# The small PE groups of a layer's preparation placed between the halves of the input projection's sections

### What is the reference?

```python
def hybrid_mixer(h_lat, h_ctx, need_ctx, w_in, ...):
    pl = jnp.split(h_lat @ w_in, split_at, axis=-1)
    pc = jnp.split(h_ctx @ w_in, split_at, axis=-1)
    hm_ctx, hm_lat = mlstm_bidirectional(mlstm_prep(pc...), mlstm_prep(pl...))
    ...  # gqa_prep: RMS norm of each head, rope; attention
    ...  # mla_prep: rmsnorm(cq) @ wuq, rmsnorm(ckv) @ wukv, norms, rope; attention
    return concatenate([mlstm_out(hm_lat, pl[3], m_norm), oa_lat, ol_lat]) @ w_out, ...

def moe_swiglu(x, router, wg, wu, wd):
    top_val, top_idx = lax.top_k(xt @ router, 2)
    combine = einsum('nk,nke->ne', softmax(top_val), one_hot(top_idx, 8))
    for e in range(8):
        out = out + combine[:, e:e+1] * ((silu(xt @ wg[e]) * (xt @ wu[e])) @ wd[e])
```

### What does the change do?

`prepare` is gone as a stage. The sections of `w_in` run in a new order (`SECTIONS`), and between the two halves of a section PE does one small group: the latent transposes in W_GQA, the products from the latents in W_OG, the gate transposes in W_Q, the grouped-query transposes in W_K, and the stabiliser transposes, the first decay rows and half of the latent head transposes in W_MV; the other half stands behind it. ScalarE and VectorE have their parts of the preparation between the splits. The small weights and the arrays of the preparation lie in slots of the ring; the quad of the modulation that was in `prepare` joins those in `heads`; `keep_warm` between preparation and heads is left out. In layer 0 the context tiles' grouped-query heads are paired so that two row groups of PE are given work in turns. In the experts the scatter's left operand is a pure one-hot, rounded, and its right one is the expert's rows times their weight, as a high part (ScalarE) and a low part (VectorE), so there are two rounded matmuls in place of one in float32; the weight of each slot comes from two one-column matmuls.

```diff
-ROWS_OF_W = (W_AVCQ, W_CKV, W_OG, W_GQA, W_MV)
+ROWS_OF_W = (W_CKV, W_AVCQ, W_GQA, W_OG, W_MV)
+SECTIONS = (W_AVCQ, W_CKV, W_GQA, W_OG, W_Q, W_K, W_MV)
+LOW_BANKS = (W_CKV, W_OG, W_K)
...
-            groups += [[("A", hs, t)] for hs in ((0, 1), (4, 5), (2, 6), (3, 7), (8, 9))]
+            groups += [[("A", hs, t) for hs in pair] for pair in (((0, 1), (3, 4)), ((2, 6), (5, 7)), ((8, 9),))]
...
-    return a[0] == b[0] == "A" and a[1][0] < 3 and b[1] == (a[1][0] + 3,) and a[2] == b[2] >= 2
+    return a[0] == b[0] == "A" and a[1][0] < 3 and b[1][0] == a[1][0] + 3 and a[2] == b[2]
...
-    return [1]
+    return []
...
-    return [(0, 2), (1, 0)] if layer == 0 else [(1, 2)]
+    return [(0, 1), (0, 2), (1, 0)] if layer == 0 else [(1, 1), (1, 2)]
...
-    return {units[(n + 1) * len(units) // (len(steps) + 1)]: step for n, step in enumerate(steps)}
+    return {units[n * len(units) // len(steps)]: step for n, step in enumerate(steps)}
...
             def project(L):
...
-                for s, w in enumerate(ROWS_OF_W):
-                    rows_product([("proj", L, s, t) for t in range(NT)], range(NT), [columns_for(L, w, t) for t in range(NT)])
+                for w in SECTIONS:
+                    if w in (W_Q, W_K):
+                        c = 0 if w == W_Q else 1
+                        banks = [product(("conv", L, 4 * c + h)) for h in range(4)]
+                        conv_half(L, c, banks, 0)
+                        (turn_gates if w == W_Q else turn_gqa)(L)
+                        conv_half(L, c, banks, 1)
+                        continue
+                    s = ROWS_OF_W.index(w)
+                    banks, columns = [product(("proj", L, s, t)) for t in range(NT)], [columns_for(L, w, t) for t in range(NT)]
+                    if w == SECTIONS[0]:
+                        pe.wait_ge(sem(f"features_{L}a"), 4)
+                    rows_half(banks, range(NT), columns, 0)
+                    if w == SECTIONS[0]:
+                        pe.wait_ge(sem(f"features_{L}a"), 8)
+                    if w == W_GQA:
+                        turn_latents(L)
+                    if w == W_OG:
+                        from_latents(L)
+                    if w == W_MV:
+                        turn_stabilisers(L)
+                        decay_rows(L, 0)
+                        turn_mla(L, range(4))
+                    rows_half(banks, range(NT), columns, 1)
+                turn_mla(L, range(4, 8))
+
...
+            def rows_half(banks, ts, columns, half):
+                w = split_tile()
+                for t, (o, full), cols in zip(ts, banks, columns):
+                    for k in range(4):
+                        mm = three(o[:, cols], features(4 * half + k, slice(t * P, (t + 1) * P)),
+                                   (w[0][:, k, cols], w[1][:, k, cols]), half + k == 0, half + k == 4)
+                    if half:
+                        mm.then_inc(full, 1)
+                if not half:
+                    mm.then_inc(tile_used, 1)
...
+            def turn_latents(L):
                 pe.wait_ge(sem(f"latent_ready{L}"), 1)
...
+            def from_latents(L):
+                for g in range(3):
+                    evacuated(pe, ("mlaT", L, g))
+                pe.wait_ge(sem(f"latent_weights{L}"), 48)
+                CT = prep[L].CT
+                for t in range(NT):
+                    o, full = product(("mlaq", L, t))
+                    for k in range(2):
+                        mm = pe.matmul(o[:, 0:LH * LQK], CT[:, k, t * P:(t + 1) * P], prep[L].wq[k], start=k == 0, stop=k == 1)
+                    mm.then_inc(full, 1)
+                    o, full = product(("mlakv", L, t))
+                    pe.matmul(o[:, :], CT[:, 2, t * P:(t + 1) * P], prep[L].wkv, start=True, stop=True).then_inc(full, 1)
+
...
+            def turn_stabilisers(L):
                 pe.wait_ge(sem(f"stabilisers{L}"), 2)
                 o, full = product(("stab", L))
-                for k, (rows, r) in enumerate(((rows_f, 1), (rows_b, 1), (rows_f, 0), (rows_b, 0))):
+                f, b = prep[L].rows_f, prep[L].rows_b
+                for k, rows in enumerate((f[1], b[1], f[0], b[0])):
...
+            def decay_rows(L, h):
+                if h == 0:
+                    pe.wait_ge(sem(f"select_ready{L}"), 1)
+                for d in range(2):
+                    o, full = product(("C", L, h, d))
+                    pe.matmul(o[:, :], SELECT[0:36, h * P:(h + 1) * P], CS[0:36, d, :], start=True, stop=True).then_inc(full, 1)
+
+            def turn_mla(L, gs):
                 pe.wait_ge(sem(f"mla_ready{L}"), 1)
-                for g in range(8):
+                pe.wait_ge(sem(f"keys_rotated{L}"), NT)
+                for g in gs:
                     o, full = product(("mlaH", L, g))
                     for t in range(NT):
-                        mm = pe.transpose(o[0:LQK, t * P:(t + 1) * P], (QR if g < 4 else KR)[:, t, g % 4, :], ident)
+                        mm = pe.transpose(o[0:LQK, t * P:(t + 1) * P], (prep[L].QR if g < 4 else prep[L].KR)[:, t, g % 4, :], ident)
...
+                def scores(here):
+                    if first_latent in here:
+                        for g in range(8):
+                            evacuated(pe, ("mlaH", L, g))
+                    to = [product(("S", L, units[i])) for i in here]
+                    for x in range(len(units[here[0]][1])):
+                        for i, (o, full) in zip(here, to):
+                            mm = score(o, units[i], x)
+                            if x == len(units[i][1]) - 1:
+                                mm.then_inc(full, 1)
 
...
-                        if not i or not side_by_side(units[i - 1], units[i]):
-                            scores(i)
                         if i + 1 < len(units) and side_by_side(units[i], units[i + 1]):
-                            scores(i + 1)
+                            scores([i, i + 1])
+                        elif not i or not side_by_side(units[i - 1], units[i]):
+                            scores([i])
                         if decay_rows_for(L, units[i]):
...
                 def scatter(i, b, n):
                     o, full = bank_ready(b, n)
                     t, c = i // 2, i % 2
-                    pe.matmul(o[:, :], SMT[:, t, :], YROW[:, 512 * c:512 * (c + 1)], start=True, stop=True).then_inc(full, 1)
+                    pe.matmul(o[:, :], SMT[:, t, :], YH[:, 512 * c:512 * (c + 1)], start=True, stop=False)
+                    pe.matmul(o[:, :], SMT[:, t, :], YL[:, 512 * c:512 * (c + 1)], start=False, stop=True).then_inc(full, 1)
...
                             o, full = bank_ready(*moe_at(p, e, "ST"))
                             for t in range(2):
-                                mm = pe.transpose(o[:, t * P:(t + 1) * P], SM[:, t, :], ident)
+                                pe.transpose(o[:, t * P:(t + 1) * P], GM[:, t, :], ident)
+                            for t in range(2):
+                                mm = pe.matmul(o[:, 2 * P:2 * P + 1], GM[:, t, :], WTOK[:, t, :], start=t == 0, stop=t == 1)
                             mm.then_inc(full, 1)
                     turn(NJ - 1)
...
+                    for t in range(NT):
                         evacuated(act, ("proj", L, ROWS_OF_W.index(w), t))
+
+                split(2)
+                rows_out(W_AVCQ)
+                split(3)
+                split(4)
+                rows_out(W_CKV)
+                both_out(W_CKV)
+                both_out(W_AVCQ)
                 act.activation(SQ[:, :, 0:256], PAVCQ[:, :, 128:384], ACT.Square)
                 act.activation(SQ[:, :, 256:416], PCKV[:, :, :], ACT.Square).then_inc(sem(f"latent_squares{L}"), 1)
+                split(5)
                 sqrt_of(L, "latent", grs[:, 0:12])
-
...
+                    act.activation(here.CT[:, g, :], o[:, :], ACT.Identity, scale=cqG[:, 2 * L + g:2 * L + g + 1] if g < 2 else cqG[:, 4 + L:5 + L])\
+                        .then_inc(free, 1)
+                split(6)
+                rows_out(W_GQA)
+                split(7)
+                both_out(W_GQA)
+                act.wait_ge(sem(f"latent_rotated{L}"), 1)
+                act.activation(SQ[:, :, :], PG[:, :, :], ACT.Square).then_inc(sem(f"gqa_squares{L}"), 1)
+                sqrt_of(L, "gqa", grs[:, 16:48])
+                for t in range(NT):
+                    o, free = take_out(act, ("mlaq", L, t))
+                    act.activation(here.QR[:, t, :, :], o[:, 0:LH * LQK].rearrange("p (h d) -> p h d", h=LH), ACT.Copy).then_inc(free, 1)
+                    o, free = take_out(act, ("mlakv", L, t))
+                    kv = o[:, :].rearrange("p (h d) -> p h d", h=LH)
+                    act.activation(here.KR[:, t, :, 0:64], kv[:, :, 0:64], ACT.Copy)
+                    act.activation(VM[:, t, :, :], kv[:, :, 64:128], ACT.Copy).then_inc(free, 1)
+                split(8)
+                rows_out(W_OG)
                 act.wait_ge(sem(f"gate_negated{L}"), 1)
```

(134 more changed lines are left out.)

439 lines of the change are left out of this document (177 added, 262 removed).

### What does the profiler show before the change?

How to read it: one execution, slowest core, us unless ns; L and a number is a source line. 1 busy time by engine, 2 the same in 40 slices (tenths; PEclk the granted TensorE clock), 3 DMA queues, 4 the chain that set the end, 5 groups by cost and what they waited for, 6 DMA issues and landing times.

```text
span 2261.2 us, 28378 instructions
## 1 busy us (share of the span) xinstructions
PE 2169.4 (96%) x10529; PEld 1732.1 (77%) x10529; DVE 1461.7 (65%) x1659; ACT 1212.0 (54%) x1256; POOL 35.5 (2%) x81
## 2 busy tenths in 40 slices
PE   6999998899999999999988999999999999999997
PEld 3796566688888888696567888878888888878786
DVE  2347465633333343646565888888888888888886
ACT  3252554333222322443464777777777777777774
POOL 1000110000000000000000000000000000000000
PEclk8999899999999999999898999999999999999999
DMA  8234242222233221135223999999999999999994
GB/s 307 87 126 161 102 153 82 94 93 93 93 100 103 93 79 42 60 122 198 75 94 112 338 361 337 366 331 361 337 352 348 348 362 337 371 330 358 336 361 154
DMA packets 246723, 483.63 MB, mean 214 GB/s; under 512 B 7895, under 2 KB 21005, under 8 KB 246653
## 3 DMA queue, kind: packets, MB, share of 16 engines
q1 hardware_dynamic: 245056, 478.84, 59.9%
q10 hardware_dynamic: 972, 2.33, 0.3%
q0 software_dynamic: 624, 1.56, 0.3%
HBM read 481.64 MB, written 1.05 MB: 213 GB/s over the span
## 4 chain that ended last, share of the span: by engine, by line
PE 88%; DVE 5%; ACT 3%; issue 2%; DMA 1%; SPq 0%; POOL 0%; DVEq 0%; ACTq 0%; POOLq 0%
PE bank L827 24%; PE bank L829 24%; PE bank L828 24%; PE bank L1025 2%; PE bank L851 2%; PE bank L1008 2%; DMA ring<-in_mod_w 1%; PE bank L843 1%; PE bank L1154 1%; PE bank L862 1%; PE bank L1182 1%; PE bank L996 1%; PE bank L998 1%; PE bank L1147 1%; PE bank L993 1%
## 5 line engine op out<-in xcount | busy, mean ns | idle before, releaser
L606 DVE TENSOR_TENSOR W2L<-ring,W2H 128x2048 fp32r<-128x2048 f32 x126 | 288.6, 2291 | 119.6 <-ACT W2H L601 119.6
L606 DVE TENSOR_TENSOR W0L<-ring,W0H 128x2048 fp32r<-128x2048 f32 x126 | 288.8, 2292 | 112.4 <-ACT W0H L601 112.4
L606 DVE TENSOR_TENSOR W1L<-ring,W1H 128x2048 fp32r<-128x2048 f32 x126 | 288.5, 2290 | 95.1 <-ACT W1H L601 95.1
L601 ACT ACTIVATE W2H<-ring 128x2048 fp32r<-128x2048 f32 x126 | 241.5, 1917 | 160.4 <-PE bank L829 154.1
L601 ACT ACTIVATE W1H<-ring 128x2048 fp32r<-128x2048 f32 x126 | 241.6, 1918 | 121.4 <-PE bank L829 121.4
L601 ACT ACTIVATE W0H<-ring 128x2048 fp32r<-128x2048 f32 x126 | 241.7, 1918 | 52.3 <-PE bank L829 52.1
L827 PE MATMUL bank<-W1H,TH 128*128 128x512 f32 x560 | 222.3, 397 | 7.4 <-DVE TL L2098 7.4
L827 PE MATMUL bank<-W2H,TH 128*128 128x512 f32 x560 | 225.1, 402 | 0.0
L829 PE MATMUL bank<-W2H,TL 128*128 128x512 f32 x560 | 218.3, 390 | 0.0
L829 PE MATMUL bank<-W1H,TL 128*128 128x512 f32 x560 | 218.2, 390 | 0.0
L828 PE MATMUL bank<-W2L,TH 128*128 128x512 f32 x560 | 218.2, 390 | 0.0
(11 more groups left out here) (331 smaller groups left out, 3916.1 us busy)
## 6 DMA issues: line engine op xcount, KB each, us to landing
ring<-in_moe_wg SPq DMA_DIRECT2D x112, 1024.0 KB, 6.8
ring<-in_moe_wu SPq DMA_DIRECT2D x112, 1024.0 KB, 6.8
ring<-in_moe_wd SPq DMA_DIRECT2D x112, 1024.0 KB, 6.8
ring<-in_mod_w SPq DMA_DIRECT2D x48, 1024.0 KB, 7.1
ring<-in_ffn_wg SPq DMA_DIRECT2D x14, 1024.0 KB, 5.0
ring<-in_ffn_wu SPq DMA_DIRECT2D x14, 1024.0 KB, 5.0
ring<-in_ffn_wd SPq DMA_DIRECT2D x14, 1024.0 KB, 5.0
ring<-in_w_in SPq DMA_DIRECT2D x16, 768.0 KB, 4.4
```

Of the source, the lines that this page charges most:

```text
L601: act.activation(hi, raw, ACT.Copy).then_inc(split_hi, 1)
L606: dve.tensor_tensor(lo, raw, hi.bitcast(F32), ALU.subtract).then_inc(split_lo, 1)
```

### How long did it take before?

| what | value |
| --- | --- |
| time, median of 3 runs | 2268.72 us (2266.88 to 2271.58) |
| the profiled execution's own time | 2263.03 us |
| its span | 2261.2 us |
| PE, VectorE, ScalarE busy | 2169.4, 1461.7, 1212.0 us |
| PE share of the chain that ended last | 88% |
| `project` of layer 0, 44 to 164 us: PE, VectorE, ScalarE busy | 118.30, 55.37, 49.66 us |
| `heads` of layer 0, 233 to 350 us: the same | 113.59, 66.64, 65.40 us |
| experts, 1230 to 2230 us: PE, VectorE busy, DMA share | 992.52, 861.06 us, 0.96 |
| `prepare` of layer 0 in the chain: gate transposes x12, grouped-query transposes x16 | 1.47, 2.40 us |
| the same: products from the latents (L951 and L954), each of 4 token tiles | 1.29 + 0.86 us |
| the same: stabiliser transposes x16 | 1.08 us |

### What happened to the run time?

The kernel now needs 1.6% less time.

The changed kernel takes 2231.57 us (median of 4 runs, 2227.31 to 2238.23), against 2267.8 us for the kernel before in the same rounds: a ratio of 0.9843, 95% interval 0.9813 to 0.9873. That is 36 us less.

The account below looks back on a forecast made before the run. PE was taken to bound the kernel. Preparation 29 us (layer 0) and 22 us (layer 1), pairing 2 and scatter 10, less 16 for new waits, gave 47 us: from 2268.7 to about 2222 us, between 2200 and 2244.

Parts of the forecast that it names:

- The preparation: Last product of w_in to first score: 61 and 54 us, less 20 needed and 12 moved to heads, gains 29 and 22.
- the length itself: Layer 0's 69 us window less some 8 us of W_MV's second half, about 61 us; layer 1's 54 us.
- the new waits: Splits in the preparation that VectorE and ScalarE reach late, in fixed order: 8 us a layer lost, 16 in all.
- the warming matmuls: In the preparation, 11.19 us and a further piece were to leave PE's path.
- the wait for modulation tiles: In the preparation, PE's wait of 7.37 us was to leave the path.
- The quad in the heads: The modulation quad's products and 4.52 us turn move to the heads, where PE is busy too: about 12 us a layer.
- the pairing: Pairing of context heads should give some 2 us.
- The scatter: Experts: 36 scatters fall from 0.92 to 0.46 us each, 16 us, less about 5 for added work: 10 us gained.
- The other side: Norms delay nearly every split: 28 halves 2.6 us late take back 73 us, about 2279 us; slower by over 0.2%: 0.03.

Follow-up runs that it names:

- the kernel that waited 12.5 us ahead of its head transposes: The kernel before without its warming matmuls between preparation and heads and with the modulation quad moved to the heads, no placement between halves: 2282.54 us, ratio 1.005.

### Why the prediction came out nearly right, step by step

The forecast was 2222 us (2200 to 2244); the measured time is 2231.57 us, 36 us less than before where 47 us had been forecast.

**The main cause.** The gain comes from the placement. Before, PE worked through the preparation in step with VectorE and ScalarE, and each small group waited for norms, rope or stabiliser rows. Between the halves of the sections the same groups find their inputs ready, and VectorE and ScalarE do their part while PE has products of w_in to do. The stage from the sections to the first score fell from 187.3 to 157.2 us in layer 0 and from 170.5 to 149.2 us in layer 1, 51.4 us in all; 22.3 us of it came back in the heads, which now hold a quad of the modulation each that was in the preparation. That the placement does it, and not the removals that go with it, is shown by the kernel before with both removals and no placement (no warming matmuls ahead of the heads, the modulation quad in the heads): 2282.5 us, 13 us slower than before (two of its eight runs took 2271.6 and 2271.8 us, still no faster than before). The changed kernel with the old scatter takes 2237.3 us. Of the 45 us between these two, their traces put 24.2 and 12.4 us, 37 us in all, into the stages up to the first score of layers 0 and 1 (180.2 to 156.0 us and 164.2 to 151.8 us). That is what the placement gives, with the new order of the sections and of the two helping engines that it needs; no run separates these. Another 9 us lie in layer 0's heads (150.0 to 141.1 us), where the work is the same but for the pairing of heads and the granted clock was 0.88 and 0.93; they are not shown to belong to the placement.

**The preparation.** The prediction took 61 us in layer 0 and 54 us in layer 1 from the last product of w_in to the first score, kept some 20 us of needed groups in each, let 41 and 34 us leave the path, and took back 8 us a layer for late splits: net 33 and 26 us. Measured: 30.1 and 21.3 us. Two of its terms were too large, and the errors partly cancelled, which was luck. The first is the length itself. The last product of w_in ended at about 178.4 us and the first score began at 229.3 us, 50.9 us; in layer 1 it was 49.4 us. The window that was read for layer 0 began while 14 us of products still ran, not 8, and both windows ended about 4 us after the first score. So 100 us stood there and not 115, and about 60 us could leave and not 75. The second is the new waits, taken as 16 us: the waits that the trace names are 1.0 us in layer 0 and 6.6 us in layer 1, of which 5.2 us is one split that stood behind the stabiliser rows in VectorE's order.

**What the leaving pieces were worth.** The prediction took the warming matmuls (11.19 us in one piece) and the wait for modulation tiles (7.37 us) as time that leaves. Each was on the chain of waits, but neither was worth its length by itself. Taking out the warming matmuls alone gave 4 us, a ratio of 0.9971; PE waited 8.9 us for VectorE in their place, and the first score came no earlier. Moving the quad alone made one run of 2277.1 us, 8 us slower, since VectorE's stabiliser rows and norms then set the time: the head transposes came only 8.1 us earlier. With both taken out and nothing else the first score of layer 0 came at 222.2 us, 7 us earlier than before; with the placement it came at 199.2 us. The pieces could leave together only because the norms left the path too.

**The quad in the heads.** Forecast: 12 us a layer, less 2 us for the pairing in layer 0, so 10 and 12 us. Measured: 12.4 and 9.9 us, 22.3 us for 22. The quad's instructions made PE busy for 11.9 us more in layer 0's heads (18.7 to 25.9 us for the products, 8.0 to 12.7 us for the turns) and for 13.1 us more in layer 1's (7.7 to 16.8 and 4.0 to 8.0 us). The pairing's 2 us were not seen: with the pairing undone the kernel took 2233.0 us, 1.4 us more, within the noise. The agreement should not be taken for more than it is. The heads of layer 1, with the same instructions, took 91.6 us at a granted clock of 0.96 in the changed kernel and 96.8 us at 0.91 in the one with the pairing undone.

**After the heads.** Nothing was forecast for the output projection and routing of layer 1, and they took 4.3 us more (57.0 to 61.3 us). The work is the same; the granted clock there was 0.84 and had been 0.88. Against full speed that is at most 9.8 and 6.8 us of those windows (an estimate, the length times what is missing to 1), so the clock may hold 3 of the 4.3 us.

**The scatter.** Forecast: 10 us. Measured: with the old scatter back an expert takes 126.13 us, with the new one 125.48 us, 5.2 us over eight; to the end of the kernel the stage is 6.6 us shorter. The median of the whole kernel rose by 5.7 us with the old scatter. So the term gave 5 to 7 us where 10 had been forecast. The rounded matmuls do cost 0.46 us in place of 0.86 us, but PE then arrives earlier at a weight tile that ScalarE and VectorE deliver late, behind two loads of ScalarE's function table of 1.28 us each: 3.6 us more of waiting in six experts. The DMA engines were at a share of 0.96 and 344 GB/s before and after, and no wait of PE for a transfer shows in these experts.

On those loads, the Trainium skill, "ScalarE: Activation LUTs", section "What ACT_TABLE_LOAD costs", gives about 1283 ns for a load, and the trace agrees (1.28 us). It adds a drain of some 1380 ns; the trace shows none as idle time, since the engine stood still only 0.29 us ahead of the first load and went on 0.02 us after it. The same section says that a per-partition pointer operand makes an activation longer by about 93 ns; here the instruction that takes an expert's rows out of PE's bank went from 0.60 to 0.69 us when its scale became such an operand, which agrees.

**The other side.** The feared way to a slower kernel, each half starting late by 2.6 us, did not happen: VectorE is busy 96.7 of 157.2 us in layer 0's section stage, and only one of 28 halves waited for long.

### What carries over to other kernels?

A chain of waits names the engine that was running, and filler counts as running. Before putting a price on warming matmuls or on work set into a gap, look at when the engine that is really awaited finishes: here VectorE's last norm came 3 us before the warming matmuls ended, so removing them could give some 3 us in that layer and no more.

Small dependent groups are best set inside a long stage of the bounding engine, with the helpers' share placed so that each group's input is ready one half tile earlier. That took some 37 us out of the two stages; removing the filler and moving the gap's work without it cost 13 us. A boundary between stages should be the same instruction in both kernels: windows that ended 4 us past the first score made each layer's preparation look 4 us longer in the prediction than it was. In a fixed order, the split that the bounding engine waits for should stand ahead of the bookkeeping that it does not (5.2 us here).

### What did the runs show of the hardware that was not expected?

The granted clock of TensorE differs from kernel to kernel in stages with nearly the same work. In layer 0's heads it was 0.93 before (229.3 to 359.5 us), 0.92 in the changed kernel, 0.93 with the old scatter put back, 0.96 with the pairing undone, and 0.88 (222.2 to 372.2 us) in the kernel that waited 12.5 us ahead of its head transposes. In the changed kernel a large part of the loss sits in one stretch, in which PE was shown as busy for 89 to 100% of the time:

```profile
230.00:240.00 10.00, 9.98 (x71) 6.75 (x70) 4.47 (x18) 5.66 (x19) 0.78 (x2) 1.00 0.55 188
240.00:250.00 10.00, 8.89 (x34) 7.87 (x35) 4.22 (x14) 4.97 (x13) 0.92 (x3) 0.56 0.47 180
250.00:260.00 10.00, 10.00 (x44) 4.94 (x43) 3.29 (x11) 2.63 (x8) 0.78 (x2) 0.59 0.12 29
260.00:270.00 10.00, 9.50 (x76) 6.83 (x74) 6.39 (x24) 4.42 (x11) 0.93 (x3) 1.00 0.47 181
```

A value of 0.56 to 0.59 over 10 us means that most of the stretch ran at the lower level, 1.2 GHz, and PE did 34 and 44 matmuls where it did 71 and 76 on either side. What PE did before the fall, in these rows, was ordinary heads work at full clock. Why it fell there was not settled. By an estimate from these rows such a stretch costs some 8 us in 20, which is as much as several of the terms that this study was about.
